# A streaming encoder layer on one core: each projection slot's small TensorE jobs issued ahead of its weight strip, not behind it

## The chip, the cores and the metric

One Trainium2 chip, and one of its cores. The metric is the device time of one execution in microseconds (us), the median over the runs of a kernel.

## The reference, cut to what matters

One layer for 2048 prompt tokens and 64 sample tokens, width 1024. The normalised input goes through one wide input projection (2832 columns). Its columns feed four head groups: A (gated linear attention, states carried over chunks of 64 tokens), B (a gated linear recurrence behind a width-4 convolution), C (stick-breaking attention) and D (a short gated convolution). Group outputs are normalised per head, go through an output projection, and a squared-ReLU MLP follows.

```python
z = hn @ w_in
(qa, ka, va, lra, ra, gb, xb, qc, kc, vc, bd, cd, xd) = split_cols(z)
log_alpha = log_sigmoid(lra @ gla_wa2 + gla_ba) / GLA_TAU            # group A, gate
o_a = head_rmsnorm(gla_chunked(s_gla, qa, ka, va, log_alpha)) * silu(ra)
xcv = causal_dwconv(xb, buf_rg, rg_conv_w) + rg_conv_b               # group B
r_gate, i_gate = sigmoid(xcv @ rg_wa + rg_ba), sigmoid(xcv @ rg_wx + rg_bx)
o_b = head_rmsnorm(linear_scan(exp(log_a), u, h_rg) * gelu(gb))
o_d = head_rmsnorm(bd * causal_dwconv(cd * xd, buf_sc, sc_conv_w))   # group D
```

## The kernel before

Three phases run one after the other: a setup phase, the front phase (normalised input, input projection, groups A, B and D, and the transposes that store keys and values), and the tail phase (attention C, output projection, MLP). Only the front phase is touched.

**Blocks and slots.** The front phase goes over four blocks of 512 prompt tokens. The first block also carries the 64 sample tokens, so there each projection result has two tiles of 288 columns; in the others it has one of 512. A block has 23 slots. Slot 0 projects the low-rank gate columns, slots 1 to 22 one strip of 128 columns each, in the order of `STRIPS_IN` (ka, xb, xb, gb, gb, qa, va, va, ra, ra, cd, cd, xd, xd, bd, bd, kc, kc, vc, vc, qc, qc). A strip is 24 matmuls: eight pieces of the depth, each as high x high, high x low, low x high of a split fp32 (`strip`, L1171 to 1191). This document writes "slot 7" for the seventh slot of a block, and E(7) for the end of its strip.

**Side jobs.** Between the strips TensorE does small jobs, each fixed to a slot of its flow (a flow is one block's prompt tokens; the sample tokens are a flow of their own that starts at slot 6 of the first block and ends in the second). Slot 2: `low_rank`, one tile "y". Slots 5 and 6: `gate`, two tiles each (g0, g1), from the convolution xcv. Slot 10: `norm` B; 19: `norm` A; 21: `norm` D, two tiles each. Slot 17: `gla_out`, two tiles. Slots 12 to 15: `update`, two chunk states each, in the two banks `us`. Transposes (`turn`) into the two banks `tp`: next block's raw rows in slots 4, 7, 8, 9 (pairs, one of a pair copied out by ScalarE and one by VectorE), its normalised rows in 13, 14, 15, 17 (VectorE), kd in 6, va in 10, k in 20, v in 22 (ScalarE), and once, in slot 11 of the second block, the cached keys ("past").

**Rings.** Strip tiles ("z") and the tiles of y, gate, norm and gla_out take turns in one ring of four PSUM banks, in the order of `ring_no`; a tile may be written once the tile four places before it is copied out (`bank_for`, L1091). The ring `tp` has two banks, so a transpose waits for the copy of the one two before (`turn`, L1099 to 1101). `update` waits in the same way for the VectorE multiplication that reads `us` two chunks earlier (L1154).

**Order on the other engines.** ScalarE and VectorE walk the same slots, in program order. ScalarE's step s first splits the weights of slot s+1 (`weights_hi`, L656 to 662), which waits until the strip of slot s-1 has ended, because it rewrites that strip's buffer. Only then does it copy out the tiles of slot s-1 (`ring_out(s-1)`, L802: first `strip_out`, then the small jobs), copy out the transposes of slot s-1 (L829), and do its own work of slot s. VectorE's step s first subtracts the low weights of slot s+1 (L870), which waits for `weights_hi`, then copies its transposes of slot s-1, and goes on (`conv_b`, `rg_input`, `rg_scan`, `states`, `norm`).

Of the kernel before, what the change touches and what calls it, by code (L numbers as in the profile page):

```python
# [20 lines left out]
NBLK = SEQ // BLK  # L21
# [36 lines left out]
def wait(eng, sem, value):  # L58

    if not (isinstance(value, int) and value <= 0):  # L60
        eng.wait_ge(sem, value)
# [267 lines left out]
def front_phase(nc, const, mixc, x_prompt, x_sample, state_gla, cache_sb_k, w_in, x_v, o_v, q_v, k_v,  # L329
# [5 lines left out]
    SLOTS = len(STRIPS_IN) + 1  # L335
# [13 lines left out]
    def at(slot, offset):  # L349

        return [f for f in flows if f.base + offset == slot]

    def block_at(slot, offset, first=0):

        b, o = divmod(slot - offset, SLOTS)
        return b if o == 0 and first <= b < NBLK else None

    def groups(b):
        return [(0, HALF), (HALF, WIDE)] if b == 0 else [(0, BLK)]
# [5 lines left out]
    def tp_jobs(slot):  # L365

        found = []
        for i in range(4):
            b = block_at(slot, RAW[i] - SLOTS, 1)
            if b is not None:  # L370
                found += [("raw", b, 2 * i, "act"), ("raw", b, 2 * i + 1, "dve")]
        found += [("kd", f.e, 0, "act") for f in at(slot, 6)]
        found += [("va", f.e, j, "act") for f in at(slot, 10) for j in range(1 if f.sample else 2)]
        if slot == PAST_AT:
            found += [("past", 0, j, "act") for j in range(2)]
        for i in range(4):
            b = block_at(slot, XN[i] - SLOTS, 1)
            if b is not None:
                found += [("xn", b, 2 * i + j, "dve") for j in range(2)]
        found += [("st", f.e, 0, "dve") for f in at(slot, 19) if f.last]  # L380
        found += [("k", f.e, j, "act") for f in at(slot, 20) for j in range(1 if f.sample else 2)]
        found += [("v", f.e, j, "act") for f in at(slot, 22) for j in range(1 if f.sample else 2)]
        return found

    ring_no, tp_no, tp_freed, us_no, norm_no = {}, {}, [], {}, {}
    tp_count = {"act": 0, "dve": 0}

    def tp_tile(kind, e, j, by):
        tp_no[kind, e, j] = len(tp_no)
        tp_count[by] += 1  # L390
        tp_freed.append((by, tp_count[by]))
# [4 lines left out]
    for job in OPEN:  # L396
        tp_tile(*job)
    for slot in range(N_SLOTS):
        if slot < NBLK * SLOTS:
            b, i = divmod(slot, SLOTS)  # L400
            for g in range(len(groups(b))):
                ring_no["z", slot, g] = len(ring_no)
        for kind, offset, many in RING_JOBS:
            for f in at(slot, offset):
                for j in range(many):
                    ring_no[kind, f.e, j] = len(ring_no)
                if kind[0] == "n":
                    norm_no[kind[1], f.e] = len(norm_no)
        for job in tp_jobs(slot):
            tp_tile(*job)  # L410
        for i in range(4):
            for f in at(slot, 12 + i):
                for c in range(2 * i, min(2 * i + 2, f.chunks)):
                    us_no[f.e, c] = len(us_no)
# [10 lines left out]
    with ExitStack() as ctx:  # L425
# [83 lines left out]
        def scale_of(i):  # L509
            n = STRIPS_IN[i - 1][0] if i else "lra"  # L510
            return GLA_DK ** -0.5 if n == "qa" else HD ** -0.5 if n == "qc" else 1.0
# [120 lines left out]
        def _(act):  # L632
# [39 lines left out]
            def full(kind, e, j):  # L672
                act.wait_ge(z_full, ring_no[kind, e, j] + 1)
                return ring_bank(kind, e, j)
# [18 lines left out]
            def strip_out(slot):  # L693
                b, i = divmod(slot, SLOTS)
                before(b, i)
                rows = 2 * RANK if i == 0 else P
                for g, (a, e) in enumerate(groups(b)):
                    bank = full("z", slot, g)
                    ins = act.activation(target(i, 0)[:, a:min(e, BLK)], bank[0:rows, 0:min(e, BLK) - a], ACT.Copy,  # L699
                                         scale=scale_of(i))  # L700
                    if e > BLK:
                        ins = act.activation(target(i, 1)[:, 0:DEC], bank[0:rows, BLK - a:e - a], ACT.Copy, scale=scale_of(i))
                    ins.then_inc(z_free, 1)
# [48 lines left out]
            def norm_root(f, kind):  # L752
                n, k = f.n, norm_no[kind, f.e]
                for j in range(2):
                    bank = full("n" + kind, f.e, j)
                    act.activation(nrs[:, j, 0:n], bank[:, 0:n], ACT.Ln, scale=1.0 / HD, bias=eps[:, 0:1]).then_inc(z_free, 1)
                act.wait_ge(z_free, ring_no["n" + kind, f.e, 1] + 1)
                act.activation(nrs[:, :, 0:n], nrs[:, :, 0:n], ACT.Exp, scale=-0.5).then_inc(nrs_ready, 1)
# [42 lines left out]

            def ring_out(slot):  # L802

                if slot < NBLK * SLOTS:
                    strip_out(slot)
                for f in at(slot, 2):
                    gate_in(f)
                for j in range(2):
                    for f in at(slot, 5 + j):
                        gates(f, j)  # L810
                for f in at(slot, 10):
                    norm_root(f, "B")
                for f in at(slot, 17):
                    gla_out(f)
                for f in at(slot, 19):
                    norm_root(f, "A")
                for f in at(slot, 21):
                    norm_root(f, "D")

            def step(slot):  # L820
                b = block_at(slot, 0)
# [268 lines left out]
        def _(pe):  # L1090
# [61 lines left out]
            def update(f, c):  # L1152
                u, r0 = us_no[f.e, c], CHUNK * (c % 2)
                wait(pe, us_used, u - 1)  # L1154
                if c == 0:
                    last = ("va", f.e, 0 if f.sample else 1)
                    pe.wait_ge(tp_free["act"], tp_freed[tp_no[last]][1])
                pe.matmul(us[u % 2][:, 0:GW], kdt[f.m][r0:r0 + CHUNK, c // 2, :], vt[f.m][r0:r0 + CHUNK, c // 2, :],
                          start=True, stop=True).then_inc(us_full, 1)
# [11 lines left out]
            def strip(slot):  # L1171
                b, i = divmod(slot, SLOTS)
                if i:
                    n = weight_no(slot)
                    pe.wait_ge(w_hi_ok, n + 1)
                    pe.wait_ge(w_lo_ok, n + 1)
                for g, (a, e) in enumerate(groups(b)):
                    bank = bank_for("z", slot, g)
                    for k in range(KT):
                        hi, lo = hn_hi[:, k, a:e], hn_lo[:, k, a:e]  # L1180
                        if i == 0:
                            pe.wait_ge(hi_ok, KT * b + k + 1)
                            pe.matmul(bank[0:2 * RANK, 0:e - a], mixc["lra_hl"][:, k, :], hi, start=(k == 0), stop=False)
                            pe.wait_ge(lo_ok, KT * b + k + 1)
                            ins = pe.matmul(bank[0:2 * RANK, 0:e - a], mixc["lra_hl"][:, k, :], lo, start=False, stop=(k == KT - 1))
                        else:
                            out, wh, wl = bank[:, 0:e - a], w_hi[n % 2][:, k, :], w_lo[n % 2][:, k, :]
                            pe.matmul(out, wh, hi, start=(k == 0), stop=False)  # L1188
                            pe.matmul(out, wh, lo, start=False, stop=False)  # L1189
                            ins = pe.matmul(out, wl, hi, start=False, stop=(k == KT - 1))  # L1190
                    ins.then_inc(z_full, 1)
# [1 line left out]
            for job in OPEN:  # L1193
                turn(job)
            for slot in range(N_SLOTS):
                if slot < NBLK * SLOTS:
                    strip(slot)
                for f in at(slot, 2):
                    low_rank(f)
                for j in range(2):  # L1200
                    for f in at(slot, 5 + j):
                        gate(f, j)
                for f in at(slot, 10):
                    norm(f, "B")
                for f in at(slot, 17):
                    gla_out(f)
                for f in at(slot, 19):
                    norm(f, "A")
                for f in at(slot, 21):
                    norm(f, "D")  # L1210
                for job in tp_jobs(slot):
                    turn(job)
                for i in range(4):
                    for f in at(slot, 12 + i):
                        for c in range(2 * i, min(2 * i + 2, f.chunks)):
                            update(f, c)


def tail_phase(nc, const, x_v, o_v, q_v, k_v, sbv_p, sbv_s, cache_sb_v, w_out, mlp_w1, mlp_w2, y_prompt, y_sample):
# [969 lines left out]
```

## Time and profile before

| | |
|---|---|
| median of the 2 runs shown | 3001.64 us (2998.83 to 3004.45) |
| the profiled execution | 3004.45 us, span of its instructions 3002.7 us |
| mean granted TensorE clock | 0.955 |
| busy over the span | TensorE 92%, VectorE 50%, ScalarE 42%, GpSimd 6% |

The span has the setup phase up to about 150 us, the front phase up to about 806 us and the tail phase behind it. A share of busy time over the whole span is a mean over these three.

### The profile page before, as it was taken

The page shows a single profiled execution, that of the slowest core. Times are in us where ns is not written, and L with a number is a line of the kernel's source. Part 1 is how long each engine was busy: PE and PEld are TensorE (multiplying, and loading weights), DVE is VectorE, ACT ScalarE, POOL GpSimd, SP SyncE. Part 2 cuts the span into 40 slices and gives each one's busy share as a digit, 9 for nine tenths or more (in the row PEclk, how much of TensorE's full clock was granted, in tenths as well). Part 3 has the DMA queues.
Part 4 walks back from the last instruction along what each step waited for, and adds up shares of the span by engine and source line. Part 5 has one row for each costly group of instructions (what it writes and reads, how often), then busy time and mean ns, then how long its engine had stood idle before and what let it go on. Part 6 is the DMA issues. An engine that isn't in the chain of part 4 may idle for free.

```text
span 3002.7 us, 36839 instructions
## 1 busy us (share of the span) xinstructions
PE 2762.3 (92%) x14685; PEld 2258.0 (75%) x14685; DVE 1496.2 (50%) x2285; ACT 1259.7 (42%) x1782; POOL 174.3 (6%) x141
## 2 busy tenths in 40 slices
PE   3699999999768999999899999889999987999997
PEld 1389777777546777777677877668777766999997
DVE  4645454545325666665445455444544434454444
ACT  3465665655333433334354333434433332332222
POOL 0000000000003000001210000121000012100001
PEclk9799999999858999999899999989999998999998
DMA  7433444333423555555355555435555453554452
GB/s 259 162 92 97 135 129 146 111 113 87 150 92 112 167 162 163 162 160 180 98 182 179 183 167 167 142 115 175 168 186 170 152 168 113 169 179 163 162 165 73
DMA packets 381615, 447.20 MB, mean 149 GB/s; under 512 B 18827, under 2 KB 289094, under 8 KB 381446
## 3 DMA queue, kind: packets, MB, share of 16 engines
q1 hardware_dynamic: 375206, 432.26, 45.3%
q10 hardware_dynamic: 6240, 12.58, 1.2%
q8 instruction: 118, 1.93, 0.3%
q14 instruction: 51, 0.42, 0.0%
HBM read 374.00 MB, written 70.79 MB: 148 GB/s over the span
## 4 chain that ended last, share of the span: by engine, by line
PE 62%; DVE 5%; ACT 2%; DMA 2%; issue 1%; POOL 1%; SPq 1%; POOLq 0%; DVEq 0%; ACTq 0%
PE t_dn L2099 10%; PE t_dn L2103 10%; PE t_dn L2100 10%; PE t_dn L2139 8%; PE t_dn L2141 7%; PE t_dn L2140 7%; PE t_ob L2037 4%; PE t_sc L2014 3%; PE t_wt L2026 2%; DVE t_left L1892 1%; PE t_sc L2018 1%; DMA out_dram<-t_yrow 1%; DVE t_st L1959 1%; DVE t_st L1956 1%; DMA t_st<-o_scratch 1%
## 5 line engine op out<-in xcount | busy, mean ns | idle before, releaser
L1935 DVE SCALAR_TENSOR_TENSOR t_xs<-t_dn,modT,t_xs 128x512 f32<-128x512 f32 (+3 forms) x816 | 448.4, 580 | 333.3 <-PE t_dn L2141 198.0
L2099 PE MATMUL t_dn<-t_h_hi,t_w1h 128*128 128x512 f32 (+1 forms) x1600 | 586.9, 367 | 5.2 <-ACT t_h_hi L1817 3.5
L2103 PE MATMUL t_dn<-t_h_lo,t_w1h 128*128 128x512 f32 (+1 forms) x1600 | 566.4, 354 | 0.8 <-POOL t_h_lo L1659 0.7
L2100 PE MATMUL t_dn<-t_h_hi,t_w1l 128*128 128x512 f32 (+1 forms) x1600 | 564.0, 353 | 0.0
L2139 PE MATMUL t_dn<-t_g_hi,t_w2h 128*128 128x512 f32 (+1 forms) x1280 | 480.5, 375 | 53.2 <-DVE t_xs L1935 42.4
L2141 PE MATMUL t_dn<-t_g_lo,t_w2h 128*128 128x512 f32 (+1 forms) x1280 | 458.3, 358 | 0.0
L2140 PE MATMUL t_dn<-t_g_hi,t_w2l 128*128 128x512 f32 (+1 forms) x1280 | 457.2, 357 | 0.0
L1969 DVE TENSOR_TENSOR t_rt<-t_rt 128x512 f32<-128x512 f32 (+1 forms) x160 | 95.8, 599 | 578.0 <-ACT t_g_hi L1830 578.0
L2099 PEld LDWEIGHTS t_dn<-t_h_hi,t_w1h 128*128 128x128 f32 x1600 | 301.7, 189 | 59.2 <-issue 21.3
L2103 PEld LDWEIGHTS t_dn<-t_h_lo,t_w1h 128*128 128x128 f32 x1600 | 300.6, 188 | 43.5 <-POOL t_h_lo L1659 3.7
L1828 ACT ACTIVATE t_rt<-t_dn 128x512 f32<-128x512 f32 (+1 forms) x160 | 83.9, 524 | 583.1 <-PE t_dn L2103 583.1
L1188 PE MATMUL f_zr<-f_hn_hi,f_w_hi 128*128 128x512 f32 (+1 forms) x880 | 321.3, 365 | 6.0 <-ACT f_gb L699 2.6
L2100 PEld LDWEIGHTS t_dn<-t_h_hi,t_w1l 128*128 128x128 f32 x1600 | 301.8, 189 | 31.4 <-issue 1.0
L2139 PEld LDWEIGHTS t_dn<-t_g_hi,t_w2h 128*128 128x128 f32 x1280 | 245.4, 192 | 104.3 <-DVE t_xs L1935 54.9
L1190 PE MATMUL f_zr<-f_hn_hi,f_w_lo 128*128 128x512 f32 (+1 forms) x880 | 312.7, 355 | 0.0
L1189 PE MATMUL f_zr<-f_hn_lo,f_w_hi 128*128 128x512 f32 (+1 forms) x880 | 312.6, 355 | 0.0
L2141 PEld LDWEIGHTS t_dn<-t_g_lo,t_w2h 128*128 128x128 f32 x1280 | 244.6, 191 | 33.4
L2140 PEld LDWEIGHTS t_dn<-t_g_hi,t_w2l 128*128 128x128 f32 x1280 | 245.7, 192 | 26.4 <-issue 1.5
L1714 ACT ACTIVATE t_aT<-t_wt 128x512 f32<-128x512 f32 (+4 forms) x168 | 87.1, 519 | 421.2 <-PE t_wt L2026 421.2
L1698 ACT ACTIVATE t_w1h<-t_raw 128x1024 fp32r<-128x1024 f32 x160 | 167.7, 1048 | 138.1 <-PE t_dn L2103 122.8
L1892 DVE TENSOR_TENSOR_SCAN t_left<-t_left 128x512 f32<-128x512 f32 (+5 forms) x168 | 183.3, 1132 | 61.9 <-ACT t_taken L1707 59.4
L870 DVE TENSOR_TENSOR f_w_lo<-f_wraw,f_w_hi 128x1024 fp32r<-128x1024 f32 x88 | 107.6, 1224 | 211.9 <-ACT f_w_hi L662 211.7
(301 smaller groups left out, 3475.0 us busy)
## 6 DMA issues: line engine op xcount, KB each, us to landing
t_raw<-in_mlp_w_dram SPq DMA_DIRECT2D x256, 512.0 KB, 4.5
t_w1l<-lo_scratch SPq DMA_DIRECT2D x120, 512.0 KB, 3.4
t_w2l<-lo_scratch SPq DMA_DIRECT2D x96, 512.0 KB, 5.8
f_wraw<-in_w_in_dram SPq DMA_DIRECT2D x88, 512.0 KB, 3.8
lo_scratch<-t_w1l SPq DMA_DIRECT2D x40, 512.0 KB, 5.4
t_raw<-in_w_out_dram SPq DMA_DIRECT2D x32, 512.0 KB, 4.9
lo_scratch<-t_w2l SPq DMA_DIRECT2D x32, 512.0 KB, 5.4
wada<-in_w_ada_dram ACTq DMA_DIRECT2D x6, 2048.0 KB, 9.3
```

Of the source, the lines that this page charges most:

```text
L1188: pe.matmul(out, wh, hi, start=(k == 0), stop=False)
L1189: pe.matmul(out, wh, lo, start=False, stop=False)
L1190: ins = pe.matmul(out, wl, hi, start=False, stop=(k == KT - 1))
L1698: act.activation(hi[:, :, :], raw[r % 3][:, :, :], ACT.Copy).then_inc(w_hi, 1)
L1892: ins = dve.tensor_tensor_scan(keep[:, j, ::-1], keep[:, j, ::-1], keep[:, j, ::-1], upto[:, j:j + 1], ALU.mult, ALU.min)
L1935: ins = dve.scalar_tensor_tensor(out=cols, in0=dn[u % 4][:, s - a:t - a], scalar=modT[:, mod + f, m:m + 1], in1=cols, op0=ALU.mult, op1=AL ...
L2099: pe.matmul(out, hi[:, k, :], h_hi[:, k, a:e], start=(i == 0), stop=False)
L2100: pe.matmul(out, lo[:, k, :], h_hi[:, k, a:e], start=False, stop=False)
L2103: ins = pe.matmul(out, hi[:, k, :], h_lo[:, k, a:e], start=False, stop=(i == KT - 1))
L2139: pe.matmul(out[:, 0:e - a], hi[:, d, :], g_hi[c % 2][:, ft, a:e], start=(ft == 0), stop=False)
L2140: pe.matmul(out[:, 0:e - a], lo[:, d, :], g_hi[c % 2][:, ft, a:e], start=False, stop=False)
L2141: ins = pe.matmul(out[:, 0:e - a], hi[:, d, :], g_lo[c % 2][:, ft, a:e], start=False, stop=(ft == 1))
```

## The change

On TensorE the strip of a slot is issued after all of that slot's small jobs, its transposes and its updates, instead of before them. The numbers of the ring (`ring_no`) follow, and in ScalarE's `ring_out` the strip's copy comes after the small jobs' copies. `step`, `weights_hi`, the copies of transposes and everything on VectorE and on the DMA queue are as before.

```diff
@@ front_phase, ring numbers
     for slot in range(N_SLOTS):
-        if slot < NBLK * SLOTS:
-            b, i = divmod(slot, SLOTS)
-            for g in range(len(groups(b))):
-                ring_no["z", slot, g] = len(ring_no)
         for kind, offset, many in RING_JOBS:
             ...
+        if slot < NBLK * SLOTS:
+            b, i = divmod(slot, SLOTS)
+            for g in range(len(groups(b))):
+                ring_no["z", slot, g] = len(ring_no)
         for job in tp_jobs(slot):
@@ ScalarE, ring_out(slot)
-                if slot < NBLK * SLOTS:
-                    strip_out(slot)
                 for f in at(slot, 2):
                     gate_in(f)
 ...
                 for f in at(slot, 21):
                     norm_root(f, "D")
+                if slot < NBLK * SLOTS:
+                    strip_out(slot)
@@ TensorE
             for slot in range(N_SLOTS):
-                if slot < NBLK * SLOTS:
-                    strip(slot)
                 for f in at(slot, 2):
                     low_rank(f)
 ...
                         for c in range(2 * i, min(2 * i + 2, f.chunks)):
                             update(f, c)
+                if slot < NBLK * SLOTS:
+                    strip(slot)
```

## Rows read from the trace of the kernel before

**Rows 1.** The page's first line.

```profile
span 3002.7 us, 36839 instructions
```

**Rows 2.** Busy time by stretch: us, then each engine's busy us (instructions), clock, DMA.

```profile
150.00:806.00 656.00, 642.74 (x3349) 518.60 (x3349) 321.81 (x467) 382.54 (x560) 0.00 (x0) 0.99 0.38 113
```

**Rows 3.** Waits of TensorE in 150 to 810 us: total, times, longest.

```profile
PE f_zr L1188 <- ACT f_gb L699: 2.6, 2, 2.1
PE f_zr L1183 <- ACT f_hn_hi L670: 2.2, 1, 2.2
PE f_tp L1132 <- ACT f_kdt L800: 1.7, 2, 1.1
```

**Rows 4.** TensorE's small jobs, third block: start, us, shapes, count [idle before].

```profile
532.65 1.98 PE L1144 MATMUL f_zr<-f_xcv,rgw 128*128 128x512 f32 x4 [0.31 <-DVE f_xcv L939]
...
548.96 0.66 PE L1132 MATMUL f_tp<-ident,xrow 128*128 128x128 f32 x4 [0.58 <-ACT f_kdt L800]
...
588.11 1.03 PE L1132 MATMUL f_tp<-ident,xrow 128*128 128x128 f32 x8
589.07 0.70 PE L1158 MATMUL f_us<-f_vt,f_kdt 64*128 64x256 f32 x4
```

**Rows 5.** ScalarE in order of time, third block, slots 1 to 20.

```profile
508.00 1.06 ACT L662 ACTIVATE f_w_hi<-f_wraw 128x1024 fp32r<-128x1024 f32 x1 [4.64 <-PE f_zr L1190]
...
513.57 1.06 ACT L662 ACTIVATE f_w_hi<-f_wraw 128x1024 fp32r<-128x1024 f32 x1 [4.03 <-PE f_zr L1190]
...
520.40 1.06 ACT L662 ACTIVATE f_w_hi<-f_wraw 128x1024 fp32r<-128x1024 f32 x1 [1.52 <-PE f_zr L1190]
...
540.30 1.06 ACT L662 ACTIVATE f_w_hi<-f_wraw 128x1024 fp32r<-128x1024 f32 x1 [0.62 <-PE f_zr L1190]
...
543.15 0.69 ACT L730 ACTIVATE f_r<-f_zr,prm 128x512 f32<-128x512 f32 x1
...
548.33 0.58 ACT L800 ACTIVATE f_kdt<-f_tp 128x512 f32<-128x512 f32 x1
...
561.74 1.06 ACT L662 ACTIVATE f_w_hi<-f_wraw 128x1024 fp32r<-128x1024 f32 x1 [1.19 <-PE f_zr L1190]
...
568.19 1.06 ACT L662 ACTIVATE f_w_hi<-f_wraw 128x1024 fp32r<-128x1024 f32 x1 [4.42 <-PE f_zr L1190]
...
574.59 1.06 ACT L800 ACTIVATE f_vt<-f_tp 128x512 f32<-128x512 f32 x2
...
588.36 1.06 ACT L662 ACTIVATE f_w_hi<-f_wraw 128x1024 fp32r<-128x1024 f32 x1 [4.87 <-PE f_zr L1190]
...
631.43 1.06 ACT L662 ACTIVATE f_w_hi<-f_wraw 128x1024 fp32r<-128x1024 f32 x1 [4.06 <-PE f_zr L1190]
...
641.04 1.06 ACT L750 ACTIVATE f_nsq<-f_oD 128x1024 f32<-128x1024 f32 x1 [3.12 <-DVE f_oA L1019]
```

**Rows 6.** VectorE in order of time, third block.

```profile
530.26 2.33 DVE L939 SCALAR_TENSOR_TENSOR f_xcv<-f_xbp,prm,f_xcv 128x512 f32<-128x512 f32 x3
...
563.97 0.68 DVE L899 COPY f_hT<-f_tp 128x512 f32<-128x512 f32 x1
...
590.67 1.53 DVE L903 TENSOR_SCALAR f_hT<-f_tp,gs,modT 128x512 f32<-128x512 f32 x2
...
593.08 0.42 DVE L953 TENSOR_TENSOR f_um<-f_us,bd_mask 128x256 f32<-128x256 f32 x1
```

**Rows 7.** ScalarE in order of time, first block, slots 9 (both rows).

```profile
218.00 1.06 ACT L662 ACTIVATE f_w_hi<-f_wraw 128x1024 fp32r<-128x1024 f32 x1 [0.32 <-PE f_zr L1190]
...
225.19 0.58 ACT L800 ACTIVATE f_hT<-f_tp 128x512 f32<-128x512 f32 x1
```

**Rows 8.** TensorE in order of time: first matmul behind two idle stretches.

```profile
244.76 0.58 PE L1188 MATMUL f_zr<-f_hn_hi,f_w_hi 128*128 128x288 f32 x1 [2.14 <-ACT f_gb L699]
...
2462.55 0.79 PE L2139 MATMUL t_dn<-t_g_hi,t_w2h 128*128 128x512 f32 x1 [8.64 <-ACT t_rt L1778]
```

**Rows 9.** Busy time by stretch behind the first of them (columns as in rows 2).

```profile
244.70:248.10 3.40, 3.34 (x14) 3.37 (x15) 0.87 (x1) 2.07 (x5) 0.00 (x0) 0.51 0.41 103
248.10:252.70 4.60, 4.60 (x36) 4.60 (x36) 0.00 (x0) 0.00 (x0) 0.00 (x0) 0.99 0.14 42
```

## Prediction, made before the changed kernel was run

> **What bounds the kernel now.** I read the page first, then the busy time by stretch, then TensorE's list of waits, and last ScalarE and VectorE in order of time over one clean block. In the front phase TensorE is busy 642.7 of 656 us at a clock of 0.99 [rows 2], and its longest waits add up to 6.5 us [rows 3]. So the front phase is bound by TensorE; nothing is to be had there but some 13 us of idle time, and any new wait of TensorE shows in full. The tail phase is not touched. The views of ScalarE and VectorE are for one question: how long after the end of a strip is each small job's input or bank ready? Both begin each step only when the strip of the slot before has ended: in slots 1 to 3 the weight split starts each time as a strip ends, after 4.64 and 4.03 us of waiting for it [rows 5]. Between 508.00 and 513.57 there is one strip and no small job, so a strip takes 5.57 us.
>
> **The change.** No instruction is added or removed, and every queue but TensorE's and part of ScalarE's keeps its order. TensorE's order was strip s, jobs s, strip s+1; it becomes strip s-1, jobs s, strip s. So each job loses one strip, 5.57 us, of lead over its producers. The producers don't get earlier: ScalarE and VectorE start step s at E(s-1), the very moment at which TensorE now asks for the jobs of slot s. Whatever these steps must deliver first is now a wait of TensorE, with the next strip queued behind it. The reordered copy on ScalarE gives at most one strip copy back, about 0.5 us.
>
> Per wait: when the job can go, counted from the strip end before it, plus what it still has to do, less what the small jobs took anyway. A pair of transposes takes 1.03 us, half a pair 0.5 to 0.66, a gate pair 1.98, an update pair 0.70, all paid before as well [rows 4]. For the third block, which has no sample work:
>
> - Slot 5, g0: wants the convolution. It ends at 532.59 [rows 6], 12.2 us after E(3) at 520.40 [rows 5]. The second strip after E(3) used to end about then (wait 0.31, [rows 4]). Now TensorE asks at 1.0 + 5.57 = 6.6. Wait 5.3.
> - Slot 6, g1: its second tile sits four places behind the first g0 tile (a ring place that moved with the strip). ScalarE frees that after weight split, table load and one sigmoid: 543.84 is 3.5 after 540.30 [rows 5], less the strip copy 2.9. Wait 1.9.
> - Slot 7: its second transpose needs the bank of kd from slot 6, which ScalarE copies last in its longest step, at 548.91, 8.6 us after the step began at 540.30 [rows 5]. Before, a strip covered this but for 0.58 [rows 4]. Now 7.5 more.
> - Slots 8 and 9: the bank of the slot before comes free by VectorE's copy, which ends at 564.65 [rows 6], 2.9 after 561.74 [rows 5]. With half a pair behind it 3.5, less 1.0: 2.5 each. Slot 10 hides most of it under norm B: 0.6.
> - Slot 12: the first update needs the last copy of va, at 575.65, 7.5 after the start at 568.19 [rows 5]. TensorE arrives at 5.6: 1.8.
> - Slots 13, 14, 15: an update waits for VectorE's read of the state two before. In slot 14 the second of the two is read until 593.50 [rows 6], 5.1 after the step began at 588.36 [rows 5]; plus the last update, 5.5, less the 1.7 of both pairs: 3.8. The same in 15. Slot 13 has no normalised rows to copy first (1.53, [rows 6]): 2.2.
> - Slot 21, norm D: wants the squares of D, which wait for all of norm A: done at 642.10, 10.6 after E(19) at 631.43 [rows 5], 9.9 without the strip copy. TensorE arrives at 1.0 + 5.6 = 6.6: 3.3.
> - Slot 22: the v transposes used to run while the next block's tokens are split; now ahead of the last strip: 1.0.
> - All other slots: producers finish one step or more earlier, so 0.
>
> Sum 36.2 us. The second block has the same shape, 42.7: slots 3 and 4 wait for sample tiles (2.0 and 1.7), slot 5 less (3.0), slot 11 "past" waits 6.9 for the va copy, which leaves nothing for slot 12. The first block, 53.3: the sample flow puts work of slots 8 to 18 between. Slot 9 waits for a copy that now comes 7.8 us after the step's start (225.77 against 218.00, [rows 7]), less a third of it: 6.2. Also strips of two tiles reach the bank of the slot's own small jobs: slot 11 waits for norm B's root and the strip copy behind it, 5.7; slots 13 and 14, with the sample recurrence ahead of the states on VectorE, 5.5 and 5.7; 16, 17, 18 and 20 together 7.0; 5 to 8 16.7; the rest 6.5. The last block has no next block to transpose: 22.5 (slot 5 4.3, 6 1.9, 8 to 10 1.3, 12 1.8, 13 to 15 3.1 each, 21 3.3, end 0.6). All waits: 36.2 + 42.7 + 53.3 + 22.5 = 154.7 us.
>
> **The clock.** Behind an idle stretch of 2.14 us [rows 8] the strip ran at a clock of 0.51, the 1.2 GHz level, for 3.4 us: 14 matmuls; behind them 36 went in 4.6 us at 0.99 [rows 8, 9]. Fourteen at the fast pace take 1.8, so the stretch lost 1.6 us. The waits above hold about 35 idle stretches of 2 us or more (11, 10, 8 and 6 by block); at 1.6 each 56. Seven are over 5 us, nearer to the 8.64 us one of the tail [rows 8]; that adds little. I take 57. Bounds: nothing, if the clock holds; and about 110, if the front's strips between slots 5 and 16 all run slow (11 strips of 5.57 us, twice as long, in three blocks would be 184, of which neighbouring waits absorb a part). I stay near the row of 2.14, as most of the waits are of its size. "TensorE: Matmul & The Clock Gate" in the Trainium skill (Part 1: The HAM clock gate) says that for modelling, the ramp penalty is under 1% of a typical kernel's span. By that the clock term would be under 30 us here and the time under 3187. The trace does not settle it: [rows 8, 9] show one fall and its price, not how many of 35 stalls bring one.
>
> **Sum.** Profiled execution 3004.5 (span 3002.7, [rows 1], plus 1.8 around it) + 155 + 57 = 3216. That execution is 2.8 above the median of the two, so I forecast 3214.
>
> **Rivals.**
> - Waits as above, clock nearly steady: 3002 + 155 = 3157, and 3185 if every second stall brings a fall. For it: the two waits for the kdt copy, 1.7 us together [rows 3], left the front's clock at 0.99 [rows 2]. Against: nearly all new stalls are as long as that of 2.14 us or longer [rows 8], and that one brought a fall. The page rule named above falls under this case.
> - The clock stays low through the runs of waits: 3157 + 110 = 3267. For it: slots 5 to 9 and 13 to 15 stall back to back. Against: the fast pace was back after 3.4 us.
> - The waits overlap: what one slot waits, ScalarE and VectorE gain for the next, and only the three large kinds (slots 5, 7, and 13 to 15) stay: 5.3 + 7.5 + 9.8 in four blocks, less 7.5 in the last, is 83, with clock 25: 3110. Against: most waits are counted from the strip end itself, at which the weight split holds ScalarE and VectorE anew in each slot.
> - The change does nothing that counts: the jobs were ready long before. Then 3002. The waits of 0.31 and 0.58 [rows 4] speak against it: two kinds of job were on the edge with a whole strip of lead.
> - Faster: the small jobs' tiles are written one strip earlier, so ScalarE and VectorE could copy them earlier and refill TensorE sooner. One mechanism, and it would need the copies to run ahead of the weight split, which they can't; it could win no more than the front's 13 us idle, 2989, and never 2%. It would decide only if all waits together stayed under that.
>
> **How the numbers follow.** Forecast, waits and part of the clock, 3185 to 3240: 0.45. Waits with steady clock, 3140 to 3185: 0.2. Slow clock throughout, 3240 to 3290: 0.15. Overlapping waits, 3065 to 3140: 0.12. Above 3290: 0.03. No effect within 2% (2942 to 3062; about what a measurement of this kernel can tell from no change): 0.04. Faster by over 2%: 0.01. The range 3140 to 3290 leaves out the ends and holds 0.8. Slower by over 2%: 0.95.
>
> **What would show it.** In the profile after: TensorE's waits in the front phase grow from some 13 to about 150 us, led by transposes waiting for the kdt copy (L1132, three times about 8 us), g0 for the convolution (L1144), updates (L1158) for VectorE's `um`, and norm D (L1150) for the squares; the front phase ends near 1018 instead of 806; its clock falls from 0.99 to about 0.85; ScalarE's waits for strips in `weights_hi` fall away in slots 8 to 10; the tail keeps its 2196 us. Wrong would be: waits of updates or transposes under 1 us, a clock still at 0.99, or a tail that changes.

## The result, and the profile after

The changed kernel takes 3244.26 us (median of 2 runs, 3243.52 to 3244.99), the kernel before 3001.64 (2998.83 to 3004.45): ratio 1.081, with a 95% interval of 1.076 to 1.086. It is slower by 243 us, 30 more than forecast and inside the range. The profile below is of an execution of 3246.66 us, whose span is 3244.8 us; against the profile of before (3002.7) that is 242 us more.

Busy time by stretch after, columns as in [rows 2]: the four blocks of the front phase, the whole front phase, and the tail phase.

```profile
149.50:416.90 267.40, 212.34 (x1272) 191.66 (x1273) 90.24 (x146) 110.91 (x194) 0.00 (x0) 0.84 0.25 77
416.90:646.10 229.20, 180.95 (x730) 134.29 (x729) 82.48 (x119) 98.13 (x139) 0.00 (x0) 0.89 0.31 92
646.10:856.60 210.50, 172.15 (x706) 127.76 (x706) 80.11 (x107) 91.68 (x122) 0.00 (x0) 0.91 0.28 83
856.60:1045.80 189.20, 164.45 (x643) 120.64 (x643) 69.82 (x95) 82.22 (x107) 0.00 (x0) 0.92 0.26 76
150.00:1046.00 896.00, 729.89 (x3349) 574.35 (x3349) 322.65 (x467) 382.45 (x560) 0.00 (x0) 0.88 0.28 82
1046.00:3244.80 2198.80, 2039.94 (x11014) 1703.23 (x11014) 1095.69 (x1750) 817.90 (x1181) 170.44 (x120) 0.95 0.49 156
```

All of the loss is in the front phase: 896 us where [rows 2] have 656; what follows keeps its 2199 us (before 3002.7 - 806 = 2197). TensorE's idle time in it went from 13.3 (656 - 642.7) to 166.1 us (896 - 729.9), by 152.8. Its busy time went from 642.7 to 729.9 with the same 3349 matmuls, by 87.2, and the clock from 0.99 to 0.88. VectorE and ScalarE are busy as long as before (322 and 382 us).

TensorE's waits in the front phase after (the same list as [rows 3]):

```profile
PE f_tp L1132 <- ACT f_kdt L800: 25.1, 3, 8.5
PE f_tp L1132 <- DVE f_hT L903: 22.3, 7, 3.3
PE f_tp L1132 <- ACT f_hT L800: 19.0, 10, 6.0
PE f_zr L1144 <- DVE f_xcv L939: 17.2, 4, 5.9
PE f_us L1158 <- DVE f_um L953: 14.5, 10, 2.9
PE f_zr L1144 <- ACT f_r L730: 13.3, 5, 3.3
...
PE f_zr L1150 <- ACT f_nsq L750: 9.5, 4, 3.9
PE f_tp L1132 <- ACT f_vt L800: 7.1, 1, 7.1
PE f_zr L1183 <- ACT f_gb L699: 5.2, 1, 5.2
```

Each line is a kind of small job (the line of its matmul) and the copy or result that it waited for. The 1.7 us for the kdt copy in [rows 3] have become 25.1. Taken in order of time, TensorE now has 41 idle stretches of 2 us or more in the front phase, where it had 2 (2.22 and 2.14 us).

In order of time, TensorE in the third block, slots 5, 6, 7, 8 and 14:

```profile
683.50 2.07 PE L1144 MATMUL f_zr<-f_xcv,rgw 128*128 128x512 f32 x2 [5.88 <-DVE f_xcv L939]
...
696.54 1.12 PE L1144 MATMUL f_zr<-f_xcv,rgw 128*128 128x512 f32 x2 [2.35 <-ACT f_r L730]
...
712.43 1.12 PE L1132 MATMUL f_tp<-ident,xrow 128*128 128x128 f32 x4 [8.31 <-ACT f_kdt L800]
...
722.25 2.08 PE L1132 MATMUL f_tp<-ident,xrow 128*128 128x128 f32 x8 [2.18 <-ACT f_hT L800]
...
777.98 1.97 PE L1132 MATMUL f_tp<-ident,xrow 128*128 128x128 f32 x8 [3.26 <-DVE f_hT L903]
```

And ScalarE's step 7 there, which answers to 540.30 to 548.91 of [rows 5]:

```profile
703.77 1.06 ACT L662 ACTIVATE f_w_hi<-f_wraw 128x1024 fp32r<-128x1024 f32 x1 [3.09 <-PE f_zr L1190]
...
711.31 0.58 ACT L699 ACTIVATE f_qa<-f_zr 128x512 f32<-128x512 f32 x1
711.79 0.58 ACT L800 ACTIVATE f_kdt<-f_tp 128x512 f32<-128x512 f32 x1
```

The step starts when strip 6 ends and delivers the bank 8.6 us later, as before. TensorE stands still for 8.31 of them, where a strip used to run. ScalarE in turn now waits for strips where it did not: the weight splits of steps 8 and 9 wait 7.80 and 3.76 us, and before step 8 began without a wait (its row of before, then the two of after):

```profile
548.81 1.05 ACT L662 ACTIVATE f_w_hi<-f_wraw 128x1024 fp32r<-128x1024 f32 x1
```

```profile
720.17 1.06 ACT L662 ACTIVATE f_w_hi<-f_wraw 128x1024 fp32r<-128x1024 f32 x1 [7.80 <-PE f_zr L1190]
...
730.71 1.06 ACT L662 ACTIVATE f_w_hi<-f_wraw 128x1024 fp32r<-128x1024 f32 x1 [3.76 <-PE f_zr L1190]
```

The clock, in stretches of slots 5, 6 and 14 of that block (columns as in [rows 2]):

```profile
677.70:693.40 15.70, 9.89 (x29) 6.63 (x30) 7.35 (x12) 4.22 (x7) 0.00 (x0) 0.78 0.12 35
693.40:703.80 10.40, 8.05 (x35) 5.64 (x34) 1.23 (x1) 7.19 (x10) 0.00 (x0) 1.00 0.19 50
...
774.80:788.30 13.50, 10.19 (x36) 7.53 (x36) 4.39 (x7) 1.58 (x3) 0.00 (x0) 0.75 0.14 39
```

Behind 5.88 and 3.26 us of idle time the clock fell; behind the 2.35 us of slot 6 it stayed at 1.00. The stall of slot 6 in the second block is as long, 2.35 us, and behind that one it fell:

```profile
472.70:479.00 6.30, 6.29 (x21) 4.57 (x22) 0.00 (x0) 4.35 (x7) 0.00 (x0) 0.73 0.39 104
```

### The profile page after: what moved, and what is told of

Same layout as the page of the kernel before. It is cut to its first block, busy times and chain, and to the rows that moved or that the text cites. A ratio compares the mean times of both kernels' runs of the same rounds, so it can differ in the third digit from the quotient of the medians.

```text
span 3244.8 us, 36838 instructions
## 1 busy us (share of the span) xinstructions
PE 2845.5 (88%) x14685; PEld 2310.9 (71%) x14685; DVE 1496.8 (46%) x2285; ACT 1260.1 (39%) x1782; POOL 174.4 (5%) x141
## 4 chain that ended last, share of the span: by engine, by line
PE 57%; DVE 5%; ACT 2%; DMA 2%; issue 1%; POOL 1%; SPq 0%; POOLq 0%; DVEq 0%; ACTq 0%
PE t_dn L2099 10%; PE t_dn L2103 9%; PE t_dn L2100 9%; PE t_dn L2139 7%; PE t_dn L2141 7%; PE t_dn L2140 6%; PE t_ob L2037 3%; PE t_sc L2014 2%; PE t_wt L2026 2%; DVE t_left L1892 1%; DMA out_dram<-t_yrow 1%; PE t_sc L2018 1%; DVE t_st L1959 1%; DVE t_st L1956 1%; DMA t_st<-o_scratch 1%
## 5 line engine op out<-in xcount | busy, mean ns | idle before, releaser
L1188 PE MATMUL f_zr<-f_hn_hi,f_w_hi 128*128 128x512 f32 (+1 forms) x880 | 342.5, 389 | 9.6 <-ACT f_nrs L756 2.4
L1189 PE MATMUL f_zr<-f_hn_lo,f_w_hi 128*128 128x512 f32 (+1 forms) x880 | 328.2, 373 | 0.0
L1190 PE MATMUL f_zr<-f_hn_hi,f_w_lo 128*128 128x512 f32 (+1 forms) x880 | 326.9, 372 | 0.0
L662 ACT ACTIVATE f_w_hi<-f_wraw 128x1024 fp32r<-128x1024 f32 x88 | 92.8, 1055 | 462.7 <-PE f_zr L1190 462.7
```

## The experiments

The theory: each small job asks one strip earlier for what ScalarE and VectorE deliver, and these are held by the weight split until the strip before has ended; the waits bring the low clock with them. All ratios are to the kernel before, measured beside each run. The first three undo one part of the change each.

**Transposes behind the strip again** (TensorE's order alone; the `tp` ring does not depend on the strip):

```diff
-                for job in tp_jobs(slot):
-                    turn(job)
                 ... updates ...
                 if slot < NBLK * SLOTS:
                     strip(slot)
+                for job in tp_jobs(slot):
+                    turn(job)
```

> The changed kernel with its transposes issued behind the strip again; the ring jobs and the updates stay ahead of it. Theory (each job ahead of its strip pays its own wait, and long waits bring the half clock with them): the waits for the copies kdt, hT and vt in front of transposes go (23 to 25 us of idle in a clean block's slots 7 to 10), as does the clock lost behind them, some 6.5 us a block; the updates of slots 14 and 15 still wait. That is about 46 us of waits and 22 of clock less than the changed kernel's 3244: about 3176. Rival (the order as such costs, whichever job stands ahead, because ScalarE's copy of the strip comes late): hardly any change, above 3225.

Measured 3182.8 us, 1.060 (1.057 to 1.063): 61 us back. The updates' waits grew meanwhile, as the profile of this run shows, from 14.5 to 43.7 us, since the transposes' waits no longer cover them:

```profile
PE f_us L1158 <- DVE f_um L953: 43.7, 17, 5.5
```

**Updates behind the strip again:**

```diff
-                for i in range(4):
-                    for f in at(slot, 12 + i): ... update(f, c)
                 if slot < NBLK * SLOTS:
                     strip(slot)
+                for i in range(4):
+                    for f in at(slot, 12 + i): ... update(f, c)
```

> The changed kernel with only the state updates of slots 12 to 15 issued behind the strip again. Theory: in the last block, where nothing else stands ahead in slots 12 to 15, those waits (2.1, 2.8, 2.9, 2.9 us) go with their slow stretches; in the other blocks slots 14 and 15 keep the transposes' wait of 3.3 us. About 28 us of waits and 16 of clock: about 3200. Rival (waits overlap, so taking one kind away gives nothing): above 3235.

Measured 3197.5, 1.065 (1.062 to 1.068): 47 us back.

**Ring jobs behind the strip again**, with the ring's numbers and ScalarE's order of before; only transposes and updates are ahead:

```diff
 (the kernel before)
+                for job in tp_jobs(slot):
+                    turn(job)
+                ... updates ...
                 if slot < NBLK * SLOTS:
                     strip(slot)
                 ... ring jobs ...
-                for job in tp_jobs(slot): ...
-                ... updates ...
```

> The kernel before with only transposes and updates ahead of the strip; gate, norm, low-rank and gla_out jobs, the ring's numbers and ScalarE's order as before. Theory: the waits for the convolution (17 us in all), for ring places (13 and 11 us) and for the squares (9.5 us) go, with their clock, 81 us less than the changed kernel: about 3163. Rival (the jobs of the bank ring cost nothing by themselves): above 3230.

Measured 3171.9, 1.057 (1.054 to 1.060): 72 us back. All three kinds of job carry a part. The parts given back add up to 181 of 243 us. That is what waits that partly hide each other would give, as the kinds share slots, and for transposes and updates the growth to 43.7 us above shows it; how the other kinds and the clock share in the missing 62 us was not measured.

**What holds the producers.** TensorE's order stays that of the changed kernel; the weight split gets a third pair of buffers (`w_hi`, `w_lo`; the sample's v tile moves into that of va to make room) and so waits for the end of the strip before last; ScalarE copies its transposes before the strip:

```diff
-        w_hi = [... for i in range(2)]; w_lo = [... for i in range(2)]
+        w_hi = [... for i in range(3)]; w_lo = [... for i in range(3)]
-                if n >= 2:      # waits for the strip of weights n - 2
+                if n >= 3:      # waits for the strip of weights n - 3
@@ ScalarE, step(slot)
-                    ring_out(slot - 1)                   # with strip_out at its end
-                    for job in tp_jobs(slot - 1): turned(job)
+                    ring_out(slot - 1)                   # without strip_out
+                    for job in tp_jobs(slot - 1): turned(job)
+                    strip_out(slot - 1)
```

> The changed kernel with a third pair of buffers for split weights, so that the split for the next slot no longer waits for the end of the strip before, and with ScalarE's copies of transposes moved ahead of the strip's copy. TensorE's order is that of the changed kernel. Theory (the waits come from the split of weights, which holds ScalarE and VectorE until a strip ends): nearly all waits go but those for the convolution in slot 5 (3 to 6 us each) and a rest in slot 7 and in the first block: 3020 to 3060. Rival (the jobs are simply too early for their inputs, whatever holds the engines): above 3180.

Measured 3065.0, 1.021 (1.018 to 1.024): 179 us back, a little above the expected span. What is left in its list of waits, the largest:

```profile
PE f_zr L1144 <- DVE f_xcv L939: 14.0, 4, 4.9
PE f_tp L1132 <- ACT f_kdt L800: 10.1, 3, 3.7
PE f_tp L1132 <- ACT f_hT L800: 6.2, 3, 5.4
PE f_zr L1183 <- ACT f_gb L699: 6.2, 1, 6.2
```

The convolution needs the copy of strip 3, two slots ahead of its own job, and ScalarE can't copy that strip before it has ended; its waits fell only from 17.2 to 14.0 us. Two edits in one run don't tell which did it, so each was run alone.

The copies' order alone:

> The changed kernel with two pairs of weight buffers as it has, and only ScalarE's copies of transposes moved ahead of the strip's copy: the second of the two edits in the run with the third pair, alone. Theory (ScalarE is held by the weight split until the strip ends, so what it copies first behind that saves one strip copy at most): 0.5 us for each of some 12 waits for ScalarE's copies, 3232 to 3242. Rival (the strip's copy is what holds ScalarE): near the 3065 of that run, under 3120.

Measured 3244.6, 1.082 (1.078 to 1.086): nothing at all, where 2 to 12 us were expected. The waits for ScalarE's copies did get shorter, from 25.1 to 23.5 us (kdt) and from 19.0 to 13.5 us (hT), but waits for VectorE's copy of such transposes, 0.5 us in all in the changed kernel, came up in their place:

```profile
PE f_tp L1132 <- ACT f_hT L800: 13.5, 6, 5.4
...
PE f_tp L1132 <- DVE f_hT L899: 5.9, 8, 0.8
```

The third pair alone:

> The changed kernel with the third pair of buffers for split weights and ScalarE's order as it is. Theory: the split no longer holds the engines, so VectorE's copies and states and the gate and norm tiles, which ScalarE copies ahead of the strip, come in time; but ScalarE's copies of transposes stay behind the strip's copy, which waits for the strip's end. The kdt copy then comes soon after that end and not 8 us behind it, the others 0.5 to 1.1 us behind: 3070 to 3110. Rival (both edits are needed, as ScalarE is held by either): above 3180.

Measured 3067.6, 1.023 (1.019 to 1.026): the whole effect of the two edits. So the wait of the weight split for the strip's end is what made the lead of one strip matter, for 177 of the 243 us. Of the other 66, the largest waits left are those for the convolution (13.9 us), the kdt copy (11.9) and the hT copies (11.1).

**One job kind alone.** The kernel before with only slot 7's transposes ahead of their strip:

```diff
+                if slot % SLOTS == 7:
+                    for job in tp_jobs(slot):
+                        turn(job)
                 if slot < NBLK * SLOTS:
                     strip(slot)
                 ...
-                for job in tp_jobs(slot):
+                for job in tp_jobs(slot) if slot % SLOTS != 7 else []:
                     turn(job)
```

> The kernel before with only the transposes of slot 7 (three of them, one per block but the last) ahead of their strip. Theory: each waits some 8 us for the copy of kd that ends ScalarE's longest step, 7.5 us more than before, and brings one slow stretch of 6.8 us (3 us): 3 x 10.5 = 32 us: 3034. Rival (the wait is only taken over from the next slots, where ScalarE then has lead): under 3012.

Measured 3025.1, 1.0072 (1.0059 to 1.0086): 23 us, 9 less than expected.

```profile
PE f_tp L1132 <- ACT f_kdt L800: 19.2, 3, 6.7
```

Three waits of 6.4 us, not 8.3. The expectation took the length from the changed kernel; here the gate and kd jobs of slot 6 still stand behind strip 6, and TensorE does them in the first 2 us of ScalarE's step. Of the 23 us, 17.5 are waits beyond the 1.7 of [rows 3], and 5.5 remain for the clock, 1.8 a stall.

**The clock: is it the idle time?** The changed kernel with useless matmuls in the waits. (The expectation counts 352 in 21 places; the kernel has 336, in 23.)

```diff
+            def fill(slot):
+                b, i = divmod(slot, SLOTS)
+                many = FILL.get(b, {}).get(i, 0)
+                ...
+                    bank = bank_for("z", slot, 0)
+                    for _ in range(many):
+                        pe.matmul(bank[:, 0:BLK], w_hi[n % 2][:, 0, :], hn_hi[:, 0, 0:BLK], start=True, stop=True)
             for slot in range(N_SLOTS):
+                fill(slot)
```

> The changed kernel with useless matmuls (128x512, about 0.23 us each at the fast pace) in 21 places of the last three blocks, ahead of the small jobs that wait, into the bank that the strip takes next: 24 in slot 5, 34 in slot 7, 9 in slots 8 and 9, 29 for the cached keys in slot 11, 13 in slots 14 and 15, and so on, each batch a little shorter than the wait it stands in. The output stays the same; 352 matmuls are added. Theory (it is the idle time that brings the half clock): the clock of these blocks rises from about 0.90 to near 1, the waits stay as long but hold work, and the 87 us that TensorE's busy time had grown by fall by about 45 for the blocks: some 3200. Rival (the half clock comes from something else in the stretch, and the idle time is innocent): 3244 or more, as work is added.

Measured 3211.3, 1.0699 (1.0683 to 1.0715): 33 us less with more work. The last three blocks, of the changed kernel and then of the filled one:

```profile
416.00:1046.00 630.00, 518.45 (x2087) 383.59 (x2085) 232.41 (x321) 272.08 (x367) 0.00 (x0) 0.91 0.29 84
```

```profile
416.00:1015.00 599.00, 559.97 (x2434) 421.02 (x2432) 232.45 (x321) 272.17 (x367) 0.00 (x0) 0.99 0.30 88
```

And the group of the useless matmuls in that kernel:

```profile
L1205 PE MATMUL f_zr<-f_hn_hi,f_w_hi 128*128 128x512 f32 x336 | 82.1, 395 | 3.7 <-ACT f_nrs L756 3.1 <-ACT f_va L699 0.5
```

The clock is back at 0.99 and the stretch is 31 us shorter (599 against 630), though it holds 82 us of matmuls that do nothing. So the idle time brings the low clock. Without those 82 us TensorE is busy for 477.9 us, 40.6 less than the 518.4 of the changed kernel; the stretch gains only 31, as the fillings run a little past the waits. The same blocks before:

```profile
335.00:495.30 160.30, 158.01 (x733) 121.42 (x732) 82.23 (x119) 97.75 (x140) 0.00 (x0) 1.00 0.44 131
495.30:652.40 157.10, 155.21 (x708) 118.66 (x707) 79.86 (x107) 91.66 (x121) 0.00 (x0) 1.00 0.38 111
652.40:803.30 150.90, 148.97 (x651) 112.50 (x649) 69.74 (x95) 82.67 (x107) 0.00 (x0) 1.00 0.34 97
```

They sum to 462.2 us. So the filling takes back about 41 of the 56 us by which busy time had grown here. That part is shown to be the clock; the other 15 may be falls behind the stalls left unfilled, or jobs that now stand alone and no longer overlap a strip, and this run doesn't tell. The waits themselves stay, and this is no fix: the kernel before is 209 us faster.

**The price of one stall.** The kernel before, with stalls of chosen length put ahead of eight quiet strips:

```diff
+        HOLD = {(1, 17): 2, (1, 19): 4, (2, 2): 2, (2, 17): 6, (2, 19): 8, (3, 2): 5, (3, 17): 10, (3, 19): 14}
@@ ScalarE, behind weights_hi
+                for k in range(HOLD.get(divmod(slot, SLOTS), 0)):
+                    act.activation(spare[:, :], mixc["scan_mask"][:, :], ACT.Copy).then_inc(held, 1)
+                    ...
@@ TensorE
+                if divmod(slot, SLOTS) in HOLD:
+                    pe.wait_ge(held, HOLD_NO[divmod(slot, SLOTS)])
                 if slot < NBLK * SLOTS:
                     strip(slot)
```

> The kernel before with eight idle stretches of TensorE put by hand ahead of quiet strips (slots 2, 17 and 19 of the last three blocks), where it waits for 2, 4, 2, 6, 8, 5, 10 and 14 extra copies of ScalarE: about 2.2, 3.5, 2.2, 4.7, 6.0, 4.1, 7.2 and 9.7 us, 40 us in all. Theory (the miss of the prediction lies in the price of one stretch): behind the two short ones the slow stretch is as behind the 2.14 us of before, about 3.4 us; behind those of 3.5 us and more it is twice as long, 6.8 us, and costs 3 us each; the sum is 40 + 2 x 1.6 + 6 x 3 = 61 us: 3063. Rival (the price is 1.6 us whatever the length): 3055, and no slow stretch over 3.5 us.

Measured 3060.8, 1.0197 (1.0178 to 1.0215), 58.7 us more. The eight stalls sum to 42.2 us:

```profile
PE f_zr L1195 <- ACT f_spare L830: 42.2, 8, 10.3
```

So the clock cost 16.5 us, 2.1 for each stall. Five of the stalls in order of time (L1195 is the strip's first matmul here), and the stretches that follow them:

```profile
476.16 0.58 PE L1195 MATMUL f_zr<-f_hn_hi,f_w_hi 128*128 128x512 f32 x1 [3.71 <-ACT f_spare L830]
...
628.79 0.80 PE L1195 MATMUL f_zr<-f_hn_hi,f_w_hi 128*128 128x512 f32 x1 [5.03 <-ACT f_spare L830]
...
698.94 0.79 PE L1195 MATMUL f_zr<-f_hn_hi,f_w_hi 128*128 128x512 f32 x1 [4.37 <-ACT f_spare L830]
...
804.55 0.80 PE L1195 MATMUL f_zr<-f_hn_hi,f_w_hi 128*128 128x512 f32 x1 [7.67 <-ACT f_spare L830]
...
831.21 0.80 PE L1195 MATMUL f_zr<-f_hn_hi,f_w_hi 128*128 128x512 f32 x1 [10.32 <-ACT f_spare L830]
```

```profile
476.20:479.40 3.20, 3.20 (x8) 2.56 (x9) 0.00 (x0) 0.54 (x1) 0.00 (x0) 0.54 1.00 321
480.00:483.00 3.00, 3.00 (x15) 2.42 (x14) 0.00 (x0) 0.00 (x0) 0.00 (x0) 1.00 0.00 0
628.80:633.00 4.20, 4.20 (x10) 3.33 (x11) 1.29 (x2) 0.57 (x1) 0.00 (x0) 0.50 0.15 46
633.40:636.00 2.60, 2.60 (x13) 2.12 (x12) 0.00 (x0) 0.00 (x0) 0.00 (x0) 0.99 0.00 0
...
699.00:704.70 5.70, 5.70 (x14) 4.45 (x15) 0.00 (x0) 0.51 (x1) 0.00 (x0) 0.50 0.23 69
705.00:708.00 3.00, 3.00 (x12) 2.02 (x11) 0.00 (x0) 0.31 (x1) 0.00 (x0) 0.98 0.00 0
804.60:807.10 2.50, 2.50 (x6) 2.04 (x7) 1.29 (x2) 0.53 (x1) 0.00 (x0) 0.50 0.00 0
807.50:810.00 2.50, 2.50 (x12) 2.02 (x12) 0.00 (x0) 0.00 (x0) 0.00 (x0) 0.99 0.00 0
831.20:834.40 3.20, 3.19 (x8) 2.52 (x9) 0.00 (x0) 0.59 (x1) 0.00 (x0) 0.50 0.42 164
```

Once matmuls run again, the low clock holds for 3.2 us behind a stall of 3.71, for 4.2 behind 5.03, for 5.7 behind 4.37, and for only 2.5 and 3.2 behind the two longest, 7.67 and 10.32. So the slow stretch does not grow with the stall: both theory (6.8 us behind every stall of 3.5 us and more) and rival (none over 3.5 us) have the single stall wrong. The sum came out nearly right, 58.7 us against 61, as the stalls were 2 us longer than expected and the clock some 5 us cheaper.

**A version that is faster than before.** The kernel before with the third pair of buffers, order untouched:

> The kernel before, order untouched, with the third pair of buffers for split weights. ScalarE and VectorE get a strip more of lead; TensorE has 11 us of idle in the front phase and little more can be had: 2992 to 3002 by the theory. Rival (the weight split's lead is what limits the front): under 2985.

Measured 2994.25 us (7 runs, 2989.13 to 2997.05) against 3002.09: 0.9974 (0.9964 to 0.9985), 8 us or 0.3% faster, as the theory had it. The longest wait left in its front phase is the very first, of 2.2 us [rows 3]; the stall of 2.14 us in front of strip 12 of the first block [rows 8] has shrunk to 0.84:

```profile
242.78 0.38 PE L1188 MATMUL f_zr<-f_hn_hi,f_w_hi 128*128 128x288 f32 x1 [0.84 <-ACT f_gb L699]
```

That stall and the fall of the clock behind it (1.6 us in the prediction) make up some 3 of the 8 us; where the rest lies was not worked out. It is the fastest kernel here.

## Why the prediction came out as it did

- **TensorE bounds the front phase and any new wait shows in full: held.** The front phase grew by 240 us, the tail by about 2.
- **Each job loses a strip of lead to producers that start at the strip's end: held, and shown** by the third pair of buffers alone, which takes 177 of 243 us back (3244 to 3067.6). One sign named for it was wrong: ScalarE's waits for strips in slots 8 to 10 did not fall away but grew, to 7.80 and 3.76 us in steps 8 and 9. Each strip now ends later, behind TensorE's own stall, and the split for the next slot waits for that.
- **The waits, 154.7 us: held**, measured 152.8. In the third block the idle time agrees slot by slot (by the working, then measured): slot 5 5.6 and 5.88 us; slot 6 1.9 and 2.35; slot 7 8.1 and 8.31; slots 8 and 9 2.5 and 2.18; slot 12 1.8 and 2.12; slots 14 and 15 3.8 and 3.26; slot 21 3.3 and 3.87. What ends the wait is not always what the working names. In slots 8 and 9 the profile has ScalarE's copy, not VectorE's, and in 14 and 15 the transposes' wait for VectorE's copy (f_hT L903), which leaves the updates nothing to wait for. One wait was overlooked, 5.2 us in slot 0 of the second block, where a ring place now waits behind the split of that block's tokens (the last line of the list of waits above). The 2.2 us behind VectorE's copy `f_strow` in the last block stood at no more than 0.6. Small overestimates elsewhere made up for both, so that the sum is within 2 us is partly luck. In the first block the working of slot 9 does not come out as written (7.8 less a third is 5.2, not 6.2); measured are 6.04.
- **The clock, 57 us: the step that missed.** TensorE's busy time grew by 87.2 us. The term was a count times a price. The count was near: 35 new stalls forecast, 39 measured. The price was too low: 1.6 us, from the one row of 2.14 us, against 2.2 measured (87.2 / 39). The stalls set by hand cost 2.1 each. That the new stalls are longer than that row is not the reason, as the two longest set by hand are followed by slow stretches of only 2.5 and 3.2 us. The price differs from stall to stall, and one row could not show its spread; what sets it stays open. Nor is all of the 87.2 us shown to be the clock: for the last three blocks the filled kernel shows it for 41 of 56.
- The page "TensorE: Matmul & The Clock Gate" of the Trainium skill (Part 1: The HAM clock gate) has the ramp penalty under 1% of a typical kernel's span. Here the 87 us are 2.9% of 3002, and the 41 us that the filling took back are over 1% by themselves. The page's sentence stands beside its account of how a kernel warms up; this one stalls some 40 times. The measurement decides.
- **The rivals.** A steady clock (3157 to 3185) is ruled out by the fall from 0.99 to 0.88, and by the filled kernel. Overlapping waits (3110): between kinds of job in one slot they exist, as the updates' waits show that grew when the transposes were put back; from slot to slot they don't take the sum down, as 152.8 us measured against 154.7 counted slot by slot show. No effect and faster are out by the result. The slow clock throughout (3267) was nearer to the time than the forecast (23 against 30 us away), though the clock did come back between stalls, as slot 6 of the third block shows at 1.00.

## What to carry to other kernels

Before a job is moved ahead of a long piece of work, list what it needs and count from which event the producer starts. Here that was the end of the same long piece, through a rewritten weight buffer, so that one strip of lead was worth all of it. Where an engine is busy 98% of a stretch, price a new stall by its length and by the low clock behind it, and take the price of the clock as a mean over several stalls, not from one. A third buffer on the producer's side took 177 of the 243 us back, more than putting any one kind of job back did (47 to 72), but it won only 8 us on the old order.

## What the runs showed of the hardware that was not expected

The two levels of the clock don't follow the length of a stall. Two stalls of the same 2.35 us, in the same slot of two blocks, were followed by clocks of 0.73 and 1.00. All eight stalls set by hand, from 2.39 to 10.32 us, cost 2.1 us of clock each in the mean, but the one of 4.37 us was followed by 5.7 us of slow matmuls and the one of 7.67 by 2.5. And useless matmuls in the waits made this kernel faster: 82 us of them took 33 us off.
